# Hybrid encoder layer on eight cores: memory attention re-associated, DeltaNet's systems laid first

### What does this kernel compute?

```python
def mla_branch(c_q, c_kv, k_rope_raw, cos, sin, q_norm, w_uq, kv_norm, w_ukv):
    ...
    q = (rmsnorm(c_q, q_norm) @ w_uq).reshape(B, S, MLA_HEADS, MLA_QK)
    ...
    kv = (rmsnorm(c_kv, kv_norm) @ w_ukv).reshape(B, S, MLA_HEADS, MLA_NOPE + MLA_V)
    ...
        s = (jnp.einsum('bqhd,bkhd->bhqk', qn, k_nope)
             + jnp.einsum('bqhr,bkr->bhqk', qr, k_rope))
        p = jax.nn.softmax(s.astype(jnp.float32) * scale, axis=-1).astype(v.dtype)
        return jnp.einsum('bhqk,bkhd->bqhd', p, v)

def chunk_gated_delta(q, k, v, g, beta):   # C = 64 tokens, one direction
    ...
    L = jnp.where(strict, jnp.einsum('bhnid,bhnjd->bhnij', kb, k) * decay, 0.0)
    A = L + jnp.eye(C, dtype=jnp.float32)
    ...
    u = tri(vb)                              # triangular solves with A
    w = tri(kb * jnp.exp(gc)[..., None])
    attn = jnp.einsum('bhnid,bhnjd->bhnij', q, k) * decay

    def step(state, inp):
        q_i, k_i, u_i, w_i, gc_i, attn_i = inp
        v_new = u_i - jnp.einsum('bhcd,bhde->bhce', w_i, state)
        o = (jnp.einsum('bhcd,bhde->bhce', q_i * jnp.exp(gc_i)[..., None], state)
             + jnp.einsum('bhij,bhje->bhie', attn_i, v_new))
        g_last = gc_i[..., -1]
        k_dec = k_i * jnp.exp(g_last[..., None] - gc_i)[..., None]
        state = state * jnp.exp(g_last)[..., None, None] + jnp.einsum('bhcd,bhce->bhde', k_dec, v_new)
        return state, o

def mem_branch(mq, mem, mem_norm_w, w_kv):
    B, S, _ = mq.shape
    kv = rmsnorm(mem, mem_norm_w) @ w_kv
    k = kv[..., :MEM_W].reshape(B, -1, MEM_HEADS, MEM_HD)
    v = kv[..., MEM_W:].reshape(B, -1, MEM_HEADS, MEM_HD)
    q = mq.reshape(B, S, MEM_HEADS, MEM_HD)
    s = jnp.einsum('bshd,bmhd->bhsm', q, k).astype(jnp.float32) * (MEM_HD ** -0.5)
    p = jax.nn.softmax(s, axis=-1).astype(v.dtype)
    return jnp.einsum('bhsm,bmhd->bshd', p, v).reshape(B, S, MEM_W)

def reference(...):
    ...
        h = rmsnorm(x, norm_mix[l])
        proj = h @ w_in[l]
        ...
        merged = (gates[:, :, 0] * (o_mla @ w_branch_mla[l])
                  + gates[:, :, 1] * (o_dn @ w_branch_dn[l])
                  + gates[:, :, 2] * (o_mem @ w_branch_mem[l]))
        x = x + merged @ w_out[l]
        h = rmsnorm(x, norm_ffn[l])
        gu = h @ ffn_w_gate_up[l]
        x = x + (jax.nn.silu(gu[..., :D_FF]) * gu[..., D_FF:]) @ ffn_w_down[l]
    return rmsnorm(x, final_norm)
```

### What does the change do?

Keys of the memory are not computed. The own memory queries are multiplied with the memory key weights (which come transposed, by head), the result is scored against the memory rows themselves, the softmax weights are multiplied with the memory rows (a second copy of them, tokens on partitions, is loaded), and that with the memory value weights. The factor of the norm of the memory rows goes once onto their transposed copy, on GpSimd, and once into the softmax weights. Features of the values are interleaved with the transposes, decays and Gram products of the keys, so that DeltaNet's systems are built before the queries, latents and own projections; VectorE takes up those works between the steps of the elimination. SP and not ScalarE and GpSimd carries the systems to memory and back. Memory and latent attention stand wholly ahead of the combination; the gates' eight steps each and the branches are laid singly or in pairs between the steps of the combination, the chain and the output. The scaled second copy of the inverse times keys (Rv) is gone, as keys and values are scaled on GpSimd instead. Inverse roots are taken as exp(-0.5 ln x) with one shorter Newton step. The query tiles are computed in halves of 64 channels. Five ring buffers and five late ones hold the weights.

```diff
-RING, LATE = 4, 6
+RING, LATE = 5, 5
+EARLY = 7
 BLK = 4096
-BRANCHES = (0, 2, 1)
+BRANCHES = (2, 0, 1)
...
+    mem_keys = w_mem[:, :512].reshape(D, MH, MHD).transpose(2, 1, 0)
...
-    add(("cq",), cols(w_in, C_Q, LORA))
+    add(("cq",), cols(w_in, C_Q, LORA).reshape(P, 1, -1), tiled(w_uq).reshape(P, 1, -1))
     add(("z",), cols(w_in, C_Z, 512))
-    add(("uq",), tiled(w_uq))
-    by_head = w_ukv.reshape(LORA, 2, 4, NOPE + DV)
-    keys = by_head[..., :NOPE].transpose(0, 2, 1, 3).reshape(LORA, H * NOPE)
-    values = by_head[..., NOPE:].reshape(LORA, H * DV)
-
-    def gate(b, i):
-        add(("gate", b, i), cols(w_in, C_GATE + b * D, D)[:, 4 * i:4 * i + 4])
-
-    gate(0, 0)
-    add(("mk",), cols(w_mem, 0, 512))
+    add(("mq",), cols(w_in, C_MQ, 512))
+    add(("mk",), mem_keys)
+    add(("ukv",), tiled(keys), tiled(values))
     add(("mv",), cols(w_mem, 512, 512))
-    gate(0, 1)
-    add(("ukv",), tiled(keys), tiled(values))
-    add(("mq",), cols(w_in, C_MQ, 512))
-    for b in (1, 2):
+    for b in (0, 2, 1):
...
-    slots = [0, 1, 2, 0, 1, 0, 2, 1, 3, 0, 1, 2, 3, 1, 0, 3, 1, 0, 3, 2, 1, 4]
-    assert len(slots) == first_late + 2
-    order = [0, 5, 6, 3, 7, 8, 2, 9, 1, 4]
+    first = {"k": 0, "v": 1, "c": 2, "q": EARLY, "cq": 3, "z": 0, "mq": 1, "mk": 4, "ukv": 2, "mv": 0, "gate00": 1, "gate01": 3,
+             "gate20": 4, "gate21": 0, "gate10": 2, "gate11": 9, "br2": 5, "br0": 1, "br1": 3, "wo0": 4, "wo1": 0}
+    order = [6, EARLY, 5, 2, 1, 8, 9, 3, 4, 0]
+    slots = [first["".join(map(str, b[0]))] for b in names[:len(first)]]
...
             def left(place):
 
-                if place == 0:
-                    filled(sp, ("oT",))
-                elif place == 1:
+                if place == 5:
+                    filled(sp, ("O",))
+                elif place == 6:
                     sp.wait_ge(vb0_ready, 1)
                     filled(sp, ("MB", CHAIN - 1))
-                elif place == 2:
-                    filled(sp, ("YT",))
-                elif place == 3:
-                    released(sp, ("st", CHAIN - 1))
-                elif place == 4:
+                elif place == EARLY:
+                    sp.wait_ge(ends_ready, 1)
+                elif place == 8:
                     filled(sp, ("oc",))
                 else:
-                    sp.wait_ge(merged_ready, 1)
-
-            for n, (name, k, width) in enumerate(names):
-                if n == 0:
-                    continue
-                if n == 2:
-
-                    sp.dma_start(pos_i[:, :], pos).then_inc(pos_landed, 16)
-                    sp.dma_start(tri[:, :, :], tables[:, T_TRI:T_TRIC].rearrange("p (t n) -> p t n", t=TT)).then_inc(tri_landed, 16)
-                    sp.dma_start(halves_of[:, :, :], tables[:, T_TRIC:T_MX].rearrange("p (t n) -> p t n", n=C)).then_inc(tri_landed, 16)
-                    for u in range(2):
-                        sp.dma_start(x1[C * u:C * u + C, :], x_own[:, 512 * u:512 * u + 512]).then_inc(own_landed, 16)
+                    filled(sp, ("O",))
+
+            def load(*name):
+                n = index[name]
+                _, k, width = names[n]
                 if before[n] is not None:
                     consumed(sp, before[n])
-                elif slots[n] >= RING:
-                    left(slots[n] - RING)
-                elif slots[n] == RING - 1:
-                    filled(sp, ("vt", TT - 1))
+                if slots[n] >= RING and (before[n] is None or before[n] == index["q",]) and name != ("q",):
+                    left(slots[n])
+                if name == ("mk",):
+                    filled(sp, ("c", 1))
                 sp.dma_start(places[slots[n]][:, 0:k * width], weights[n]).then_inc(w_landed[slots[n]], 16)
+
+            load("v")
+            sp.dma_start(tri[:, :, :], tables[:, T_TRI:T_TRIC].rearrange("p (t n) -> p t n", t=TT)).then_inc(tri_landed, 16)
+            sp.dma_start(halves_of[:, :, :], tables[:, T_TRIC:T_MX].rearrange("p (t n) -> p t n", n=C)).then_inc(tri_landed, 16)
+            load("c")
+            load("q")
+            load("cq")
+            load("z")
+            filled(sp, ("ms",))
+            sp.dma_start(mrow[:, :, :], mrow_in).then_inc(mrow_landed, 16)
+
+            for t in range(TT):
+                for p in range(2):
+                    released(sp, ("G", t, p))
+                for b in range(SYS[t] // H):
+                    r = slice(B32 * b, B32 * b + B32)
+                    first = 32 * t + H * b
+                    sp.dma_start(lb[first:first + H].rearrange("h r c -> r h c"),
+                                 LX[r, t, :, :, B32 * (b % 2):B32 * (b % 2) + B32].rearrange("r p j c -> r (p j) c")).then_inc(lb_out, 16)
+            consumed(sp, index["q",])
+            sp.wait_ge(lb_out, 16 * N_SYS // H)
+            sp.dma_start(systems[:, :, :, :], lb.rearrange("(q s) r c -> q s r c", s=2)).then_inc(sys_in, 16)
+            load("mq")
+            sp.wait_ge(AT_in, 1)
+            sp.wait_ge(dec_in, TT)
+            sp.dma_start(in_block[:, :, :, :], tables[:, T_MX:T_ALL].rearrange("p (i t n) -> p i t n", i=3, t=TT)).then_inc(in_block_landed, 16)
+            load("mk")
+            load("ukv")
+            load("mv")
+            load("gate", 0, 0)
+            load("gate", 0, 1)
+            load("gate", 2, 0)
...
+            sp.wait_ge(sys_done, 1)
+            sp.dma_start(fb.rearrange("(q s) r c -> q s r c", s=2), systems[:, :, :, :]).then_inc(fb_out, 16)
+            sp.wait_ge(kr_roped, 1)
+            sp.wait_ge(q_roped, 1)
+            sp.wait_ge(fb_out, 16)
+            for t in L5:
+                for b in range(SYS[t] // H):
+                    r = slice(B32 * b, B32 * b + B32)
+                    first = 32 * t + H * b
+                    sp.dma_start(Fc[r, t, :, :], fb[first:first + H].rearrange("h r c -> r h c")).then_inc(Fc_in, 16)
+            sp.wait_ge(memr_ready, 1)
+            for u in range(2):
+                sp.dma_start(x1[C * u:C * u + C, :], x_own[:, 512 * u:512 * u + 512]).then_inc(own_landed, 16)
+            for name, _, _ in names[index["gate", 2, 1]:]:
+                load(*name)
...
+            feature_tile(3, K8)
+            feature_tile(4, K8)
...
+            feature_tile(5, K8[:4])
+            pe.wait_ge(own_twice, 1)
             for t in range(TT):
                 turned(("kt", t), kT, cols(t))
-            pe.wait_ge(q_ready, 2)
...
+            feature_tile(5, K8[4:])
...
+            feature_tile(6, K8[:4])
+            decay_rows(0)
+            feature_tile(6, K8[4:])
+            decay_rows(1)
+            unit_products("G", (0,), kT, kT)
+            feature_tile(7, K8[:3])
+            decay_rows(2)
+            unit_products("G", (1,), kT, kT)
+            feature_tile(7, K8[3:6])
+            decay_rows(3)
+            unit_products("G", (2,), kT, kT)
+            feature_tile(7, K8[6:])
+            need(("q",))
+
+            def q_tile(ct):
+                key = ("q", ct)
+                claim(pe, key)
+                for k in K8:
                     for u in range(2):
...
+                        first = ct * P + C * u
+                        m = pe.matmul(half(key, u, SL), w("q")[:, k, first:first + C], hT[:, k, 0:SL], start=k == 0, stop=k == KD - 1)
+                m.then_inc(full(key), 1)
+
+            decay_rows(4)
+            unit_products("G", (3,), kT, kT)
+            q_tile(0)
+            q_tile(1)
+            unit_products("G", (4,), kT, kT)
+            q_tile(2)
+            q_tile(3)
...
-            need(("mk",))
-            for h in range(MH):
-                key = ("mk", h)
-                claim(pe, key)
-                for k in K8:
-                    if h == 0:
-                        pe.wait_ge(memn_ready, k + 1)
-                    m = pe.matmul(bank(key, P, MEM), w("mk")[:, k, h * MHD:(h + 1) * MHD], memT[:, k, :], start=k == 0, stop=k == KD - 1)
-                m.then_inc(full(key), 1)
-            gate_piece(0, 2)
-            gate_piece(0, 3)
-            need(("mv",))
-            for i in range(2):
-                key = ("mv", i)
-                claim(pe, key)
-                for k in K8:
-                    m = pe.matmul(bank(key), memT[:, k, i * P:i * P + P], w("mv")[:, k, :], start=k == 0, stop=k == KD - 1)
-                m.then_inc(full(key), 1)
...
+            need(("mk",))
+            released(pe, ("mqT",))
+            for n in range(4):
+                key = ("qp", n)
+                claim(pe, key)
+                for k in range(2 * n, 2 * n + 2):
+                    for j in range(2):
+                        for u in range(2):
+                            at_col = (4 * (k % 2) + 2 * j + u) * C
+                            for c in range(2):
+                                m = pe.matmul(half(key, c)[:, at_col:at_col + C],
+                                              w("mk")[:, 2 * u + j, k * P + C * c:k * P + C * c + C], mqT[:, j, C * u:C * u + C],
```

(195 more changed lines are left out.)

1083 lines of the change are left out of this document (554 added, 529 removed).

### What does the profiler show before the change?

One profiled execution on the slowest core, in us unless ns is written; L12 is line 12 of the kernel. 1 busy time (PEld: TensorE's weight loads), 2 busy tenths in 40 slices (PEclk: granted clock), 3 DMA queues, 4 the chain that ended last, 5 costly groups with the idle time before them and its releaser, 6 DMA issues.

```text
span 402.9 us, 6221 instructions; the slowest of 8 cores (391.5 to 402.9 us)
## 1 busy us (share of the span) xinstructions
PE 345.4 (86%) x2589; PEld 207.9 (52%) x2589; DVE 189.5 (47%) x417; ACT 80.2 (20%) x166; POOL 59.3 (15%) x72
## 2 busy tenths in 40 slices
PE   0899999999997763999999979778936899999992
PEld 0677777788644331854444323556522364454440
DVE  1434999546687578699842112347563110000002
ACT  2211122114635221001042322201000110110021
POOL 0064000000200253100026550343000000000000
PEclk9988888889999995888898889999977988888898
DMA  7996050030409956528095744980899999999921
GB/s 163 317 358 212 1 209 2 0 105 10 202 1 327 337 206 148 168 73 346 26 373 131 239 184 137 325 374 6 286 314 331 319 347 347 351 335 345 390 108 28
DMA packets 13920, 85.39 MB, mean 212 GB/s; under 512 B 6292, under 2 KB 6420, under 8 KB 8884
## 3 DMA queue, kind: packets, MB, share of 16 engines
q1 hardware_dynamic: 7664, 81.30, 58.7%
q10 hardware_dynamic: 5556, 2.50, 2.6%
q0 software_dynamic: 672, 1.18, 1.3%
HBM read 83.54 MB, written 1.44 MB: 211 GB/s over the span
## 4 chain that ended last, share of the span: by engine, by line
PE 78%; DVE 7%; ACT 5%; issue 4%; ACTq 3%; DMA 3%; SPq 0%; DVEq 0%
PE psum L807 18%; PE psum L796 17%; PE psum L1270 6%; PE psum L935 5%; PE psum L991 4%; PE psum L982 4%; PE psum L1120 3%; DMA ring<-w_k 3%; PE psum L1130 3%; ACTq L1412 3%; PE psum L1059 2%; PE psum L1017 2%; PE psum L848 2%; PE psum L855 2%; PE psum L840 1%
## 5 line engine op out<-in xcount | busy, mean ns | idle before, releaser
L807 PE MATMUL psum<-hT,ring 128*128 128x272 f32 x256 | 73.6, 461 | 11.8 <-DMA ring<-w_k 11.8
L807 PEld LDWEIGHTS psum<-hT,ring 128*128 128x128 f32 x256 | 58.1, 227 | 26.6 <-issue 11.7
L1559 DVE SCALAR_TENSOR_TENSOR act_s<-psum,small,silu_g 128x128 f32<-128x128 f32 x11 | 3.9, 351 | 62.8 <-ACT silu_g L1306 62.8
L796 PE MATMUL psum<-late,h2T 128*64 128x256 f32 x224 | 30.7, 436 | 0.0
L935 PE MATMUL psum<-ring,hown 128*64 128x512 f32 x96 | 26.9, 690 | 2.7 <-ACT sig L1306 2.7
L796 PEld LDWEIGHTS psum<-late,h2T 128*64 128x64 f32 x224 | 17.9, 156 | 11.8 <-issue 1.4
L796 PE MATMUL psum<-ring,h2T 128*64 128x256 f32 x128 | 17.6, 438 | 0.4 <-DVE h2T L1556 0.4
L991 PE MATMUL psum<-ring,memT 128*128 128x512 f32 x32 | 17.1, 702 | 0.0
L982 PE MATMUL psum<-memT,ring 128*128 128x256 f32 x64 | 16.5, 427 | 0.0
L1306 ACT ACTIVATE silu_g<-psum,small 128x128 f32<-128x128 f32 x11 | 4.0, 367 | 60.3 <-PE psum L796 60.3
L935 PEld LDWEIGHTS psum<-ring,hown 128*64 128x64 f32 x96 | 6.8, 149 | 17.4 <-issue 17.2
(11 more groups left out here) (284 smaller groups left out, 508.0 us busy)
## 6 DMA issues: line engine op xcount, KB each, us to landing
late<-w_gu SPq DMA_DIRECT2D x7, 2048.0 KB, 25.5
ring<-w_gate SPq DMA_DIRECT2D x6, 2048.0 KB, 10.1
ring<-w_gu SPq DMA_DIRECT2D x4, 2048.0 KB, 28.3
ring<-w_br SPq DMA_DIRECT2D x3, 2048.0 KB, 9.8
late<-w_down SPq DMA_DIRECT2D x3, 2048.0 KB, 33.0
ring<-w_down SPq DMA_DIRECT2D x2, 2048.0 KB, 20.9
hT<-xT SPq DMA_DIRECT2D x4, 544.0 KB, 12.1
ring<-w_k SPq DMA_DIRECT2D x4, 512.0 KB, 13.4
```

Source lines behind the costliest of these rows:

```text
L796: m = pe.matmul(half(key, u, width), lhs(k), block_w[:, k - ks[0], u * width:(u + 1) * width], start=first and k == ks[0], stop=last and k ...
L807: m = pe.matmul(bank(("kv", ct, b), P, TOK // 2), wk[:, k, ct % 4 * P:ct % 4 * P + P], hT[:, k, b * TOK // 2:(b + 1) * TOK // 2], start=k ...
L1559: return dve.scalar_tensor_tensor(out=o, in0=a, scalar=scalar, in1=b, op0=op0, op1=op1)
```

### What were the times without the change?

| | us |
| --- | --- |
| median time of 3 runs (range) | 402.09 (401.55 to 404.08) |
| span of the profiled execution, the slowest core | 402.9 |
| spans of the eight cores | 391.5 to 402.9 |
| TensorE busy | 345.4 (86%) |
| VectorE busy | 189.5 (47%) |
| ScalarE busy | 80.2 (20%) |
| GpSimd busy | 59.3 (15%) |
| memory scores and memory values on TensorE, the short products | 1.3 and 1.2 |
| moved by the transfers | 85.39 MB at a mean 212 GB/s |

### Faster or slower?

New time over old: 0.9415, so faster.

The changed kernel takes 379.94 us (median of 4 runs, 378.83 to 381.88) where the kernel before takes 403.08 us (4 runs, 401.55 to 405.71): 23.1 us less; without the 381.88 the ratio is 0.9415, with a 95% interval of 0.9367 to 0.9462. The experiments ran on other chips, whose granted clocks and whose times of the kernel before differ, so each is held against kernels run beside it. An execution in which one die (four of the eight cores) ran clearly longer than the other, at a lower clock, is left out of that ratio and of the table of the experiments, but for the chip of e1 to e4, where this was so in nearly all and only those far above the rest are left out.

What follows compares the result with a forecast made beforehand. The prediction took the kernel to be bound by TensorE, filled in most stages. It summed 402 - 9 - 2 - 9 - 8 + 5 = 379 us, rounded up to 380, with a range of 366 to 393 us.

Steps and rivals of the forecast that it cites:

- the memory attention: Memory products on TensorE: re-association puts 27.4 us of matmuls in place of 36.1, so 9 us off the path.
- the query tiles and the scaling: Query tiles computed in halves and the second scaling dropped: about 2 us saved together.
- idle time of 112 to 157.5 us: Ahead of the combination: DeltaNet's memory round trip starts earlier, giving back 9 of 15.8 idle us on TensorE.
- filled waits: Combination and tail: gates and branches laid between the steps fill 8 of 15.2 idle us.
- the clock and the weight stream: Combination and feed-forward: denser work gets a lower clock, and weight buffers free late; 5 us charged for both.
- The other side: Feed-forward: weights queued until the chain's end arrive late, fillers lengthen the chain; 409 us, slower by over 1% given 0.08.

Runs made afterwards that it cites:

- e1: Changed kernel with only the memory attention back in its old order of multiplication: 385.2 us, beside 399.7 us for the kernel before on the same chip.
- e4: Kernel before with ScalarE's query-latent copy moved ahead of the last two tiles' stores: 401.0 us, against 399.7 us unaltered on the same chip.

### Why was the prediction right, and which of its steps were not?

The prediction was 380 us, in a range of 366 to 393, as 402 less 9 for the memory attention, 2 for the query tiles and the scaling, 9 for idle time of 112 to 157.5 us, 8 for filled waits, plus 5 for the clock and the weight stream. Measured were 379.94 us. The total and its direction were right. Two terms were off, the idle time ahead of the combination (13.8 us over a wider stretch, and not 9) and the charge for the feed-forward (7.4 us and not 5), and they offset each other; 3.4 us came from the start of the kernel, where no term stood. That the total came out at 380 is in part luck.

The main cause of the measured outcome is two things of about the same size. First, TensorE has 10.3 us less of matmuls in the memory attention (25.8 us for 36.1), and with the old multiplication put back alone the kernel took 376.1 us where the changed one took 367.3 on the same chip, 8.8 us more (8 us by the median spans of the dies). Second, gates and branches fill the waits of the chain and of DeltaNet's output, whose idle time went from 8.8 to 2.5 us; with these laid in one block ahead of the chain the stretch from there to the feed-forward took 52.6 us for 39.8, the feed-forward gave 5.6 back, and the spans of the dies grew by 7 us (371 for 364; the one pair of times, 379.7 against 367.3, has a lower clock in it as well). The kernel before had part of this filling, so that the change's own share is somewhat less. With the memory attention undone and the fillers in blocks at once, no gain could be seen: 389.4 and 391.0 us, with 390.3 for the kernel before on that chip, from one execution.

Step by step:

- *Memory attention, 9 us.* Right in sum, and nearly so in its parts: the forecast had 27.4 us of new matmuls and the trace has 25.8. The pairs of 64 columns cost 4.5 and 3.9 us and not 5.5 each; scores and rows 8.6 and 8.8 and not 8.2 each.
- *Query tiles in halves and the scaling, 2 us.* The tiles went from 7.4 to 4.9 us of TensorE; no run undid them alone, and what the scaling gave isn't shown.
- *Nine of the idle us of 112 to 157.5 back, as DeltaNet's round trip starts earlier.* Mis-sized, and with a step left out. The whole stretch up to the combination lost 13.8 idle us (20.3 to 6.6). The reason given, the early start, fits: moving only the issue of the stores off ScalarE in the kernel before emptied the longest wait there (7.7 us) and gave 13.4 us of another one behind the elimination, and no time. But these microseconds did not come out in full at the end: with this order kept and memory attention and fillers undone, the feed-forward started 14.2 us earlier than in the kernel before with its stores on GpSimd, and took 75.6 us for 67.0.
- *Eight of 15.2 idle us filled, in combination and tail alike.* The amount is right, 7.1 us (16.0 to 8.9), and the place is not: the combination, which the forecast called half-idle and which was busy for 23.3 of 30 us, gave 0.8 of it (7.2 to 6.4), as most of its idle time lies between instructions that wait for nothing that the profile shows, and chain and output gave 6.3. The fillers were worth more than their idle time, since the clock in DeltaNet's output rose from 0.70 to 1.00 (it was 0.58 with no filler in the chain at all); the forecast counted the clock only against them.
- *5 us charged for clock and weight stream.* Too little for the stream, and with the wrong sign for the clock; this is the step that failed. The prediction saw the stream running at its rate from 286 to 386 us (one slice of it at 406 GB/s, above the 356 that it read) and the buffers coming free at the chain's end, and still took the feed-forward to be TensorE's. That held in the kernel before, where 73.6 us of matmuls at a clock of 0.83 stood beside a stream of about 100 us that had a lead of 40. Now the stage starts 33.0 us earlier and the stream ends only 25 us earlier (about 362 us for 387), as its first issue moved by 30.7 us and a last block of the output projection is in it. The clock rose to 0.94, which made the matmuls 5.7 us shorter (67.5 for 73.1 us), and TensorE waited 13.1 us for weights; the stage took 81.0 us, a net loss of 7.4. With half of the gate/up transfers left out, on another chip, it took 68.1 us without such a wait, and the kernel some 13 us less than the changed one would take there.
- *The other side*, weights that come late for 409 us, named the right mechanism at a multiple of its size: the waits are 13 us and not a whole stage at the queue's rate.

On a chip that granted 0.95 over most of the kernel the same change brought 16.6 us (367.3 for 383.9, one execution of the changed kernel; 13 us by the median spans of the dies, 364 for 377) and not 23.1. That fits with the account, but wasn't taken apart: the same memory matmuls are shorter there (22.8 for 25.8 us), and the feed-forward, bound by the stream, takes 82.5 us there too.

### What carries over to other kernels?

A stage that ends the kernel with both TensorE and the weight stream near full is priced by both: work out when its first and last transfers can be issued and landed, since what is won ahead of it counts only as far as the stream comes earlier too. A matmul saved ahead of the stream's first issue still counts: the 7.5 to 10 us of the memory attention were worth 8 to 9 at the end. Here some 13 us stand in waits for feed-forward weights; halving the gate/up transfers emptied them, and issuing them earlier wasn't tried.

Independent matmuls laid between the steps of a latency-bound chain (short steps that each wait for the one before) were worth their waits and the clock of what follows; between steps whose waits no semaphore explains they were worth some 2 us at most. And a wait is not removed by freeing the engine that it names: ask which work of that stretch ends last, here VectorE's elimination, before a copy or a queue is moved.

### What did the runs show of the hardware?

The clock followed the pauses, and not the density of matmuls alone. In DeltaNet's output it was 0.58 and 0.59 in the three kernels with a bare chain, 0.70 in the kernel before, and 1.00 with fillers (0.93 in one profile of five); ahead of it, in the bare chain, TensorE had been busy for about half of 8.7 us (4.46 us), with waits of 0.6 us between the steps.

In dense work the clock was seen at 0.81 to 0.83 and at 1.00. With half of the gate/up transfers left out it was 0.82 while the stream ran and 1.00 in the 25 us after it had ended, with TensorE as full. Neither the stream nor cores that were done explain that. The changed kernel had 0.81 with its weights at 124 GB/s, and 1.00 at 345 GB/s in the first 11 us of the feed-forward, equally full; and in the kernel with half of the transfers all eight cores were full in the first 6 of those last 25 us, at 1.00 each. First the changed kernel, then one core of the other (stretch, busy us of PE, PEld, DVE, ACT and POOL, granted PE clock, DMA share, GB/s):

```profile
31.60:101.80 70.20, 70.20 (x495) 55.36 (x497) 46.71 (x91) 21.23 (x41) 11.43 (x12) 0.81 0.37 124
288.80:300.00 11.20, 11.20 (x100) 7.01 (x100) 1.18 (x6) 2.76 (x7) 0.00 (x0) 1.00 1.01 345
```

```profile
328.00:334.00 6.00, 6.00 (x55) 3.75 (x53) 0.35 (x1) 0.53 (x2) 0.00 (x0) 1.00 0.00 1
```

What sets the clock in dense work stays open. It also differed from chip to chip: the same kernel had 0.83 up to the combination on one and 0.95 on another.

Inside groups of small matmuls of the combination TensorE stopped for up to 3.6 us with nothing to wait for that the profile shows, in every kernel. The chain of work of the changed kernel, start, us, what:

```profile
226.94 0.63 PE psum L1212 x32
227.57 0.47 PE psum L1207 x32
228.25 3.62 issue
231.87 0.85 PE psum L1166 x12
```

The pause lies within one group recorded as 16, of which four were through. Such pauses make 4.9 of the 6.4 idle us of the combination; their cause stays open.
